# One chunk of the delta rule: the state's product joined to G v before the inverse instead of after it

## What was changed

u becomes T (G v + a sm). The product a sm reads `ar`, the a that is loaded with the chunk's inputs, and starts an accumulation in bank 2, in the place where `mm_p1` was; G v is added to the same bank, ScalarE copies the sum to `gv`, and one product with T gives u. The transposes of a, the copies to `atm` and `p1`, and `mm_p1` are gone; semaphore counts follow.

```diff
@@ ScalarE: turned(i, n), and rwkv(i)
-                dst, b = ((vtm, 2), (atm, 3), (btm, 6), (ktm, 6))[n]
-                act.wait_ge(sem("mm_turn"), 4 * i + n + 1)
+                dst, b = ((vtm, 2), (btm, 6), (ktm, 6))[n]
+                act.wait_ge(sem("mm_turn"), 3 * i + n + 1)
...
-                act.wait_ge(sem("pe_tile"), step("mm_p1", i))
-                nc.scalar.activation(p1[:], bank[2][:].rearrange("p (c t) -> p c t", c=4), ACT.Copy)\
-                    .then_inc(sem("act_tile"), 1)
...
                 act.wait_ge(sem("pe_tile"), step("mm_gv", i))
-                nc.scalar.activation(gv[:], bank[4][:], ACT.Copy).then_inc(sem("act_tile"), 1)
+                nc.scalar.activation(gv[:], bank[2][:], ACT.Copy).then_inc(sem("act_tile"), 1)
@@ TensorE: joined(i, lv, t)
-                        pe.wait_ge(sem("turned"), 4 * i + 1 + g)
+                        if g == 0:
+                            pe.wait_ge(sem("turned"), 3 * i + 1)
@@ TensorE: rwkv(i)
                 turn(bank[2], lambda c: vt[:, c])
-                turn(bank[3], lambda c: ar[:, c, 0])
                 attend(scores, i, 0)
...
                 key_products(i, 0)
-                for g in range(2):
-                    pe.wait_ge(sem(f"tt_ready{g}"), 2 * i + 2)
-                for h in range(RH):
-                    last = pe.matmul(bank[2][f[h % 2], (h // 2) * P:(h // 2 + 1) * P], atm[:, h * HD:(h + 1) * HD],
-                                     tt[:, h], start=True, stop=True)
-                last.then_inc(sem("pe_tile"), 1)
+                pe.wait_ge(sem("tt_ready0"), 2 * i + 2)
+                pe.wait_ge(sem("dve_tile"), step("sm_ready", i))
+                for c in range(4):
+                    pe.matmul(bank[2][:, c * P:(c + 1) * P], ar[:, c, 0], sm[:, c], start=(c == 0), stop=False,
+                              skip_group_check=True)
                 pe.wait_ge(sem("mm_gq_out"), 4 * i + 2)
                 key_products(i, 1)
                 attend(turned_weights, i, 1)
                 pe.wait_ge(sem("mm_gq_out"), 4 * i + 4)
                 for h in range(RH):
-                    last = pe.matmul(bank[4][:, h * HD:(h + 1) * HD], gq[:, slot(h), 0], vtm[:, h * HD:(h + 1) * HD],
-                                     start=True, stop=True)
+                    last = pe.matmul(bank[2][:, h * HD:(h + 1) * HD], gq[:, slot(h), 0], vtm[:, h * HD:(h + 1) * HD],
+                                     start=False, stop=(h == RH - 1), skip_group_check=True)
                 last.then_inc(sem("pe_tile"), 1)
                 attend(attended, i, 1)
 
                 pe.wait_ge(sem("act_tile"), step("gv_ready", i))
+                pe.wait_ge(sem("tt_ready1"), 2 * i + 2)
                 for h in range(RH):
-                    pe.matmul(bank[3][:, h * HD:(h + 1) * HD], tt[:, h], gv[:, h * HD:(h + 1) * HD],
-                              start=(h == 0), stop=False, skip_group_check=True)
-                pe.wait_ge(sem("dve_tile"), step("sm_ready", i))
-                for c in range(4):
-                    last = pe.matmul(bank[3][:, c * P:(c + 1) * P], p1[:, c], sm[:, c], start=False, stop=(c == 3),
-                                     skip_group_check=True)
+                    last = pe.matmul(bank[3][:, h * HD:(h + 1) * HD], tt[:, h], gv[:, h * HD:(h + 1) * HD],
+                                     start=(h == 0), stop=(h == RH - 1), skip_group_check=True)
                 last.then_inc(sem("pe_tile"), 1)
                 attend(scores, i, 2)
```

More of the change, by code:

```diff
@@ L126 @@
 STEPS = (
-    ("p1_ready", "gv_ready", "u_ready", "y_ready", "y_squared", "y_dev"),
+    ("gv_ready", "u_ready", "y_ready", "y_squared", "y_dev"),
     ("sm_ready", "s_sum", "s_ready"),
-    ("mm_p1", "mm_gv", "mm_u", "mm_s", "mm_y"),
+    ("mm_gv", "mm_u", "mm_s", "mm_y"),
     ("mm_mean", "mm_var"),
@@ L281, in program @@
         xx = mb.put("xx", [P, RH, P])
-        p1 = mb.put("p1", [P, 4, P])
         yv = mb.put("yv", [P, 4, P])
@@ L323, in program @@
         mb = Map(nc, big)
+        mb.at += rup(RW * 4)
         vtm = mb.put("vtm", [P, RW])
-        atm = mb.put("atm", [P, RW])
         btm = mb.put("btm", [P, RW])
@@ L1103, in rwkv @@
                 turned(i, 0)
-                turned(i, 1)
                 attend(weighed, i, 0)
@@ L1109, in rwkv @@
                 attend(turned_weights, i, 0)
+                turned(i, 1)
                 turned(i, 2)
-                turned(i, 3)
                 if before:
@@ L2363, in rwkv @@
                 attend(attended, i, 0)
-                pe.wait_ge(sem("turned"), 4 * i + 3)
+                pe.wait_ge(sem("turned"), 3 * i + 2)
                 turn(bank[6], lambda c: kt[:, c])
@@ L2405, in rwkv @@
                               gq[:, slot(h), 1], start=False, stop=False, skip_group_check=True)
-                pe.wait_ge(sem("turned"), 4 * i + 4)
+                pe.wait_ge(sem("turned"), 3 * i + 3)
                 for c in range(4):
```

## The program it belongs to

```python
def step(S, inp):
    r_t, w_t, k_t, v_t, na_t, nb_t = inp
    sa = jnp.einsum('bhij,bhj->bhi', S, na_t)
    S = S * w_t[:, :, None, :] + sa[..., None] * nb_t[:, :, None, :] + v_t[..., None] * k_t[:, :, None, :]
    return S, jnp.einsum('bhij,bhj->bhi', S, r_t)
S, ys = lax.scan(step, wkv0.astype(f32), seq)
```

## The kernel as it stood

| what | value |
|---|---|
| median of 3 runs | 1927.76 us (1921.32 to 1929.58) |
| profiled execution, its own time | 1922.29 us |
| its span in the profile | 1920.4 us |
| mean granted TensorE clock | 0.988 of full speed |
| TensorE matmul (PE) busy | 1845.5 us (96%) |
| VectorE (DVE) busy | 1041.3 us (54%) |
| ScalarE (ACT) busy | 477.7 us (25%) |
| chain that ended last, share of TensorE | 84% |
| chain that ended last, share of VectorE | 9% |

### Profiler output for the unedited kernel

How to read it: one execution, slowest core, us unless ns; L and a number is a source line. 1 busy time by engine, 2 the same in 40 slices (tenths; PEclk the granted TensorE clock), 3 DMA queues, 4 the chain that set the end, 5 groups by cost and what they waited for, 6 DMA issues and landing times.

```text
span 1920.4 us, 31359 instructions
## 1 busy us (share of the span) xinstructions
PE 1845.5 (96%) x12463; PEld 1759.1 (92%) x12463; DVE 1041.3 (54%) x1297; ACT 477.7 (25%) x829; POOL 497.8 (26%) x302
## 2 busy tenths in 40 slices
PE   5999999999999979999989899999999999999998
PEld 5999999888999978888878899999999999999998
DVE  5977514777569846667768665454445544400000
ACT  4222224444321124444521222122221222100000
POOL 2222222222224310011112232322332233343322
PEclk9999999999999989999999899999999999999999
DMA  4122231344675693355454243333333222473221
GB/s 176 66 88 74 81 90 45 124 143 153 202 207 169 191 268 84 99 150 139 130 168 158 85 164 113 110 131 110 110 110 127 90 95 77 160 294 105 78 88 48
DMA packets 172495, 244.72 MB, mean 127 GB/s; under 512 B 60112, under 2 KB 129408, under 8 KB 171392
## 3 DMA queue, kind: packets, MB, share of 16 engines
q1 hardware_dynamic: 124744, 150.90, 25.2%
q10 hardware_dynamic: 47656, 92.46, 14.0%
HBM read 173.26 MB, written 88.87 MB: 136 GB/s over the span
## 4 chain that ended last, share of the span: by engine, by line
PE 84%; DVE 9%; issue 2%; DMA 2%; SPq 2%; ACT 1%; ACTq 0%; DVEq 0%
PE bank L2032 53%; PE bank L2573 13%; PE bank L2116 4%; PE bank L2138 2%; PE bank L2301 2%; PE bank L2492 1%; PE bank L2283 1%; PE bank L2052 1%; DVE gq L1621 1%; DVE nsum L1361 1%; PE bank L2184 1%; PE bank L2389 1%; DVE ob L1668 1%; PE bank L2249 1%; DVE qrt L1380 1%
## 5 line engine op out<-in xcount | busy, mean ns | idle before, releaser
L2032 PE MATMUL bank<-ahi,whi 128*128 128x344 f32 x1776 | 574.9, 324 | 0.7 <-ACT vst L868 0.6
L2032 PE MATMUL bank<-ahi,wlo 128*128 128x344 f32 x1776 | 568.1, 320 | 0.0
L2032 PE MATMUL bank<-alo,whi 128*128 128x344 f32 x1776 | 567.5, 320 | 0.0
L734 POOL TENSOR_SCALAR whi<-wraw 128x1024 fp32r<-128x1024 f32 x130 | 151.1, 1162 | 1159.9 <-PE bank L2032 811.5
L2032 PEld LDWEIGHTS bank<-ahi,whi 128*128 128x128 f32 x1776 | 334.3, 188 | 10.8 <-issue 8.4
L2032 PEld LDWEIGHTS bank<-alo,whi 128*128 128x128 f32 x1776 | 334.2, 188 | 1.5 <-issue 1.4
L2032 PEld LDWEIGHTS bank<-ahi,wlo 128*128 128x128 f32 x1776 | 334.2, 188 | 0.0
L736 POOL TENSOR_TENSOR wlo<-wraw,whi 128x1024 fp32r<-128x1024 f32 x130 | 319.9, 2461 | 10.8
L1958 DVE TENSOR_TENSOR ug<-bank,nrs 128x344 f32<-128x344 f32 x132 | 68.0, 516 | 231.0 <-PE bank L2032 230.0
L2573 PE MATMUL bank<-hhi,whi 128*128 128x344 f32 x528 | 168.2, 320 | 1.7 <-DVE yst L2015 1.1
L2573 PE MATMUL bank<-hhi,wlo 128*128 128x344 f32 x528 | 168.0, 319 | 0.0
(11 more groups left out here) (332 smaller groups left out, 3037.5 us busy)
## 6 DMA issues: line engine op xcount, KB each, us to landing
wraw<-in_wst SPq DMA_DIRECT2D x136, 512.0 KB, 3.5
hloT<-hlo_st ACTq DMA_DIRECT2D x22, 516.0 KB, 2.8
hlo<-hloT ACTq DMA_DIRECT2D x22, 516.0 KB, 9.8
gT<-stage ACTq DMA_DIRECT2D x16, 516.0 KB, 3.6
nq<-nqs SPq DMA_DIRECT2D x16, 512.0 KB, 3.4
nq<-nq SPq DMA_DIRECT2D x16, 512.0 KB, 4.6
out_qkT<-stage ACTq DMA_DIRECT2D x12, 516.0 KB, 2.9
gring<-gT ACTq DMA_DIRECT2D x12, 516.0 KB, 4.0
```

Source lines behind the costliest of these rows:

```text
L734: nc.gpsimd.tensor_scalar(whi[:, s], wraw[:, s], 1.0, 0.0, ALU.mult, ALU.add).then_inc(sem("w_hi"), 1)
L2032: last = pe.matmul(out[:, 0:PC], wpart[a][:, s, k], by[b][:, k, n * PC:(n + 1) * PC], start=(k == 0 and (a, b) == (0, 0)), stop=(k == KD - ...
```

## Forecast, written ahead of the run

TensorE was taken to set the pace in the chunks, with short waits for VectorE. 8 x (0.92 + 0.25) = 9.4 us, taken as 9 us, gave 1919 us, 0.45% less; run-to-run spread widened the range to 1911 to 1926 us.

## Timing with the edit

The edit saved 0.59% of the run time.

| | before | after |
|---|---|---|
| median | 1927.59 us (1917.49 to 1930.46, 6 runs) | 1914.51 us (1911.21 to 1916.53, 6 runs) |
| profiled execution, its own time | 1922.29 us | 1913.81 us |
| its span | 1920.4 us | 1912.0 us |
| mean granted TensorE clock of that execution | 0.988 | 0.986 |
| TensorE matmul busy | 1845.5 us | 1838.7 us |

The ratio after to before is 0.9941, with a 95% interval of 0.9915 to 0.9966. That is 11.4 us of 1927.6 us, and the interval runs from 6.6 to 16.4 us. The two profiled spans differ by 8.4 us.

What follows compares the result with a forecast made beforehand.

Steps and rivals of the forecast that it cites:

- favoured side: Whole kernel: within 0.5% of the time before, chance 0.53, against 0.42 for faster and 0.05 for slower by over 0.5%.
- the state's product: Its old place ahead of the third unit's scores: moving it brings scores and chunk end about 0.95 us earlier, 0.92 summed.
- The transposes of a: Ahead of the first scores, which also need the attended rows' copy: of 0.44 us a chunk only some 0.25 come back.
- The slot between the two halves of the key products: Where T a stood: the second half waits for VectorE's masks, the moved state product refills the wait, nothing gained or lost.
- The way to a slower kernel: Moved product ends behind the masks, the sum's 0.6 us copy lies open: adds 8.9 + 4.8 us, some 1932 us.
- The ScalarE copies: Copies that ScalarE loses with the change: they filled idle time; the sum holds no gain for them.
- 8 x (0.92 + 0.25): Sum over eight chunks of the state product's old place and the transposes: 9.4 us, taken as 9 us.
- The fear that waits on VectorE would eat some of it: Over the chunks: some slack may be eaten by waits on VectorE, so 9 us was taken instead of 9.4 us.

## Review

### Why the prediction was right

The kernel became faster: 1914.51 us against 1927.59 us, 0.9941 of it (0.9915 to 0.9966). The prediction was 1919 us with a range of 1911 to 1926 us. Its favoured side, less than half a per cent, was narrowly missed: 0.59% was measured, with half a per cent inside the interval. That the time lies in the range owes something to the 15 us that were allowed for spread: 9 us less was forecast, 13.1 us less was measured.

**The main cause** is the 0.95 us a chunk that the state's product cost behind the product with T. That product stood ahead of the third unit's scores, from which VectorE's chain and the end of the chunk follow. The measure is the chunk period: the time from the start of one chunk's second half of the key products to that of the next chunk's, at full clock. With an unread copy of the product put back at that place the chunk period went from 34.30 to 35.25 us. The prediction had this term at 0.95 us in its text and at 0.92 us in its sum.

**The transposes of a** were taken at 0.25 us a chunk, not the full 0.44 us, because the first scores wait for the copy of the attended rows as well. Put back alone, they cost 0.30 us.

**The slot between the two halves of the key products** was held to be worth nothing, since the second half waits for VectorE's masks. With the slot empty the wait grew from 0.28 to 1.47 us and the period did not fall (34.36 us). This is why a change that takes two groups, 14.1 us as listed, out of TensorE's queue is not worth their sum: the product T a was free where it stood, and the gain came from moving another product into its place. The way to a slower kernel that the prediction named, the moved product ending behind the masks, did not come about: in the changed kernel TensorE still waits 0.28 us for the masks behind it.

**The ScalarE copies** were said to fill idle time. With both TensorE pieces back and the copies still gone, the period was that of the kernel before, 35.54 us, and the time 1.0014 of it.

**The mis-sized term is the count, "8 x (0.92 + 0.25)".** The period of a chunk fell by 1.24 us, but chunk 0 gives nothing: chunk 1 waits for a transfer. TensorE was ready for it at 705.8 us (714.66 less a wait of 8.87 us) in the kernel before and at 707.9 us (715.48 less 7.61 us) after; with the transposes put back at 705.2 us, with the product put back at 708.4 us, with the slot empty at 704.4 us. Chunk 1 began at 714.5 to 715.5 us in all five, in no order with those. (The execution with both pieces put back is left out: it came to the key products of chunk 0, ahead of that wait, some 5 us later than the others.) So seven chunks count, 7 x 1.24 = 8.7 us, against 9.4 us of the sum. The fear that waits on VectorE would eat some of it did not come true.

**What stays open:** 8.7 us lie inside the interval of 6.6 to 16.4 us, but the medians differ by 13.1 us; against 19 later runs of the kernel before, on one chip (1916.21 to 1937.57 us, median 1924.64 us), the changed kernel's median is 10.1 us lower. That the two profiled spans differ by nearly the same, 8.4 us, is chance: the changed kernel's profile has a fall of TensorE's clock in a chunk that cost some 4.4 us (last section), and the profile before has none there. Much of the spread goes with the clock: the 19 runs had 0.990 of full speed in the fastest and 0.978 to 0.981 in the three slowest. An estimate of the time at full clock is each run's time multiplied by its mean granted clock; it is rough, since waits for other engines do not shorten with TensorE's clock. Its means are 1898.5 us for the 19 runs before, 1886.8 us for the changed kernel's 6, and 1899.2 us for 10 runs with both pieces put back. By this estimate the gain is 11.7 us, and the two pieces take all of it away. So no second cause beside them is shown, but some 3 us more hang on them than the seven periods hold, and where in the execution these lie no run shows.

### What to carry to other kernels

An engine that is 96% busy still has slots in which its work is free: those that end in a wait for another engine. Before counting a removed product as a gain, look at what ends last behind it; and look for work whose time lies open and that fits into the freed slot, as the state's product did here. When multiplying a gain per pass by the number of passes, leave out the passes that end in a wait for a transfer.

### What the runs showed of the hardware

TensorE's clock fell inside the chunks, where the engine was hardly idle, and one fall cost more than the change gives in a chunk. TensorE's granted clock (the share before DMA's) in three stretches of the changed kernel:

```profile
core 0: us, PE busy (x) PEld busy (x) DVE busy (x) ACT busy (x) POOL busy (x), PEclk, DMA share, GB/s
...
760.00:780.00 20.00, 19.07 (x164) 15.67 (x163) 15.25 (x24) 10.26 (x25) 0.00 (x0) 1.00 0.40 99
780.00:800.00 20.00, 19.71 (x148) 18.47 (x149) 11.54 (x19) 4.46 (x13) 0.00 (x0) 0.74 0.25 72
800.00:820.00 20.00, 18.97 (x166) 15.69 (x166) 14.64 (x23) 10.92 (x26) 2.58 (x4) 1.00 0.77 226
```

From 781 to 790 us the granted clock was 0.50. The timeline of TensorE there:

```profile
777.91 2.00 PE L2376 MATMUL bank<-vtm,gq 128*128 128x64 f32 x16 [0.35 <-DVE gq L1616]
780.20 3.16 PE L2296 MATMUL bank<-vg,pt 128*128 128x64 f32 x16 [0.30 <-DVE pt L1670]
783.15 3.62 PE L2384 MATMUL bank<-gv,tt 128*128 128x64 f32 x16
786.70 2.08 PE L2278 MATMUL bank<-kg,qg 64*128 64x128 f32 x16
788.72 2.07 PE L2392 MATMUL bank<-ar,sm 128*128 128x128 f32 x8
790.72 1.20 PE L2395 MATMUL bank<-gq,vtm 128*64 128x128 f32 x16
```

The product with T takes 3.62 us instead of 1.96 us, the scores 2.08 us instead of 1.16 us, and the next group is back near full speed. The clock went to half, 1.2 of 2.4 GHz. Before it fell, TensorE had waited 0.35 and 0.30 us and run groups of products with 64 columns. The Trainium skill, "TensorE: Matmul & The Clock Gate", Part 1 (The HAM clock gate), gives the clock gate these two states, 1.2 and 2.4 GHz; the durations here, which nearly doubled, agree. This chunk's period was 814.59 - 775.40 = 39.19 us instead of about 34.8 us (the kernel before has 36.06 us there, less 1.24 us), so one such fall costs some 4.4 us, by this estimate from the rows.

With the slot between the key products empty, two of the chunk periods in the trace have such a fall: 41.35 and 40.40 us, where the changed kernel has 36.94 and 33.75 us at full clock. In the mean of 10 runs the granted clock was 0.9824, against 0.9857 in the mean of the changed kernel's 6 runs, 0.9861 in 19 runs of the kernel before and 0.9855 in 10 runs with both pieces put back. The difference of 0.0033 times 1919 us is some 6 us, by this estimate, and the medians differ by 6.5 us (1920.97 against 1914.51 us). Multiplied by its clock, the time is 1886.9 us with the slot empty and 1886.8 us in the changed kernel. So by this estimate the clock accounts for the whole of the lost time, and at full clock the product in the slot costs nothing. That the emptier slot makes the clock fall more often fits these numbers, but no run isolates it from the longer wait that comes with it.
